# Turning normed blocks by transposing DMAs instead of TensorE in a hybrid decoder layer

## The diff under test

The 16 prompt blocks of the second norm and the first norm's 8 blocks of tiles 2 and 3 are no longer turned by TensorE. SyncE issues a transposing DMA for each, from the normed block in SBUF to the turned one in SBUF, and VectorE then multiplies the turned block in place by the norm's weight, two pairs after the scaling for `x` and at new places for `h`. Waits of ScalarE that guard the normed blocks' buffers now name the DMA. Some small matmuls on the identity (`warm`) are put at the start, and the turning of the pooling weights comes one pair earlier.

```diff
-XTURN = ({2: 0, 4: 1, 5: 2, 6: 3},) + 2 * ({2: 0, 3: 1, 5: 2, 6: 3},)
+XTURN = ({2: 0, 4: 1, 5: 2, 6: 3},) + 2 * ({3: 0, 4: 1, 6: 2, 7: 3},)
 XSTAT = ({1: 0, 3: 1, 4: 2, 5: 3},) + 2 * ({1: 0, 2: 1, 4: 2, 5: 3},)
...
 # TensorE
+            def warm(n):
+                for _ in range(n):
+                    e.matmul(bank(4)[:, 0:128], lhsT=ident[:, :], rhs=ident[:, :], start=True, stop=True)
...
-                        if p == 2:
+                        if p == 1:
                             turn_pool()
...
-                    if t >= 2 and p < 2:
-                        turn(f"h{t - 2}_{p + 2}", 6 + p)
-                    if t < 3 and p in XTURN[t]:
-                        i = XTURN[t][p]
-                        turn(ahead(t, i), 6 if t == 0 else 6 + i % 2)
+                    if t == 0 and p in XTURN[t]:
+                        turn(ahead(t, XTURN[t][p]), 6)
...
-                    if i >= 2:
-                        turn(f"h{t}_{i - 2}", 6 + i % 2)
-                    elif t == 3:
-                        turn(f"h2_{i + 2}", 6 + i % 2)
...
-                    if H == 0 and j < 2:
-                        turn(f"h3_{j + 2}", 6)
...
             e.wait_ge(*made_ident())
+            warm(40)
             for i in range(4):
                 turn(f"x0_{i}", 6 + i % 2)
+                warm(10)
...
 # ScalarE, before it overwrites a normed block's buffer
-                    e.wait_ge(*turned_ps(f"{name[0]}{m // 4}_{m % 4}"))
+                    before = f"{name[0]}{m // 4}_{m % 4}"
+                    if name[0] == "h":
+                        e.wait_ge(*l_turn[m % 3](before))
+                    else:
+                        e.wait_ge(*(turned_ps if m < 8 else l_turnx[m % 3])(before))
...
 # VectorE, turn(name)
+                if name not in ("hs", "x0s") and (name[0] == "h" or seq(name) >= 8):
+                    e.wait_ge(*(l_turn if name[0] == "h" else l_turnx)[seq(name) % 3](name))
+                    e.tensor_tensor(out=to, in0=to, in1=cst_sb[:, g:g + 8].unsqueeze(2).to_broadcast([128, 8, n]),
+                                    op=ALU.mult).then_inc(*turned.now(name))
+                    return
...
 # VectorE, in_proj(t)
-                    if t >= 2 and p < 2:
-                        turn(f"h{t - 2}_{p + 2}")
+                    if t >= 2 and p in (0, 1, 3):
+                        turn(f"h{t - 2}_{(1, 2, 0, 3)[p]}")
...
 # VectorE, out_proj(t)
-                    if i >= 2:
-                        turn(f"h{t}_{i - 2}")
-                    elif t == 3:
-                        turn(f"h2_{i + 2}")
+                    if t < 3 and i == 3:
+                        turn(f"h{t}_0")
+                    elif t == 3 and i < 3:
+                        turn(f"h2_{i + 1}")
...
 # VectorE, up_proj(H)
-                    if H == 0 and j in (1, 2):
-                        turn(f"h3_{j + 1}")
+                    if H == 0 and 1 <= j <= 4:
+                        turn(f"h3_{j - 1}")
...
 # SyncE
+            def turn(t, i):
+                n = 4 * t + i
+                name = f"h{t}_{i}"
+                if n == 0:
+                    e.wait_ge(*d_new_s(0))
+                e.wait_ge(*h_scaled(name))
+                e.dma_start_transpose(out=h2T[:, :, n * 128:(n + 1) * 128], in_=HB[n % 3]).then_inc(*l_turn[n % 3].now(name))
+
+            def turn_x(t, i):
+                n, name = 4 * t + i, f"x{t}_{i}"
+                if i == 0:
+                    e.wait_ge(*in_mm(t - 2, "gb", 3))
+                e.wait_ge(*scaled(name))
+                e.dma_start_transpose(out=hT[t % 2][:, :, i * 128:(i + 1) * 128], in_=normed(name)).then_inc(*l_turnx[n % 3].now(name))
...
+            turn_x(2, 0)
             for i in range(3):
+                turn_x(2, i + 1)
                 load_xn(f"x3_{i}")
...
                     spill(t, i)
+                    if i > 0:
+                        turn(t, i - 1)
                     if t < 3 and i > 0:
                         load_xr(t + 1, i - 1)
+                turn(t, 3)
                 if t < 3:
                     load_xr(t + 1, 3)
                 if t == 0:
                     store_small_states()
                     load_xn("x3_3")
+                    for i in range(4):
+                        turn_x(3, i)
```

More of the change, by code:

```diff
@@ L229, in build_nc @@
         l_xr = [sig(f"l_xr{i}", 16) for i in range(4)]
+        l_turn = [sig(f"l_turn{i}", 16) for i in range(3)]
+        l_turnx = [sig(f"l_turnx{i}", 16) for i in range(3)]
         l_xd = [sig(f"l_xd{i}", 16) for i in range(NXD)]
@@ L330, in turn @@
                 placed[("turn", name)] = b
-                e.wait_ge(*(h_scaled if name[0] == "h" and name != "hs" else scaled)(name))
+                e.wait_ge(*scaled(name))
                 if ("turn", b) in emptied:
@@ L548, in stats @@
                     else:
-                        e.wait_ge(*turned_ps("x3_3"))
+                        for i in range(1, 4):
+                            e.wait_ge(*l_turnx[(12 + i) % 3](f"x3_{i}"))
                 elif name == "ys":
-                    e.wait_ge(*turned_ps("x3_3"))
+                    for i in range(1, 4):
+                        e.wait_ge(*l_turnx[(12 + i) % 3](f"x3_{i}"))
                 elif name in ("h0_0", "h0_1"):
@@ L654, in in_proj @@
                 for p, pair in enumerate(PAIRS):
+                    if t == 1 and p == 2:
+                        wp_scaled()
                     if t < 3 and p in XSTAT[t]:
@@ L661, in in_proj @@
                     if t == 1:
-                        if p == 2:
-                            wp_scaled()
-                        elif 3 <= p <= 6:
+                        if 3 <= p <= 6:
                             fold(p - 3)
@@ L709, in tap0 @@
                     elif q == 2:
-                        e.wait_ge(*turned_ps("h3_3"))
+                        e.wait_ge(*l_turn[0]("h3_3"))
+                        e.wait_ge(*l_turn[1]("h3_1"))
                     else:
@@ L830, in turn @@
                         to = hT[t % 2][:, :, i * 128:(i + 1) * 128]
-                        if t >= 2 and i == 0:
-                            e.wait_ge(*in_mm(t - 2, "gb", 3))
-                    else:
-                        if name == "h0_0":
-                            e.wait_ge(*d_new_s(0))
+                    else:
                         to = h2T[:, :, seq(name) * 128:(seq(name) + 1) * 128]
+                if name not in ("hs", "x0s") and (name[0] == "h" or seq(name) >= 8):
[3 more added lines that the diff above has]
+                    return
                 e.wait_ge(*turned_ps(name))
```

## What the kernel has to compute

```python
h = rmsnorm(x, norm_mix)                       # x: (B, T, 1024), T = 2048 per prompt
u, gb, gc, v = split(h @ w_in, 4)              # 512 channels each
a = per_group(trailing_means(u) - u) @ w_pool * pool_scale    # windows 2, 4, 8, 16
b = gb * causal_conv3(gc * v)
x = x + concat(a, b) @ w_out
h = rmsnorm(x, norm_ffn)
up = causal_conv3(h @ w_up) + bias             # 2 * 2816 channels
val, gate = split(up, 2)
x = x + (silu(gate) * val) @ w_down
y = rmsnorm(x, norm_final)                     # also the new states
```

## Baseline

| what | before |
|---|---|
| median of 3 runs | 700.8 us |
| the profiled execution's own time | 701.29 us |
| its span on the slowest core | 699.6 us |
| TensorE busy, share of the span | 675.2 us, 97% |
| VectorE busy | 446.3 us, 64% |
| ScalarE busy | 323.7 us, 46% |
| GpSimd busy | 190.1 us, 27% |
| chain that ended last | TensorE 89%, DMA 9%, ScalarE 1% |

### One profiled run, no edit

The page is one execution under the profiler, slowest core; times in us unless marked ns, Lnnn a source line. Parts: engine busy times, 40 slices in busy tenths (PEclk is TensorE's granted clock), DMA queues, the critical chain, the costliest instruction groups (busy, mean ns, idle before and its releaser), DMA issues.

```text
span 699.6 us, 11587 instructions; the slowest of 8 cores (696.1 to 699.6 us)
## 1 busy us (share of the span) xinstructions
PE 675.2 (97%) x3704; PEld 322.3 (46%) x3704; DVE 446.3 (64%) x595; ACT 323.7 (46%) x631; POOL 190.1 (27%) x286
## 2 busy tenths in 40 slices
PE   2999899999999999999999999999999999999996
PEld 1454445444455445444444444444444444444442
DVE  4496857866656988888886132247777777733233
ACT  4364646454377666656655120125545545422112
POOL 3278302305101453543433000003434242320000
PEclk9999999999999999999999999999999999999999
DMA  8998636042986988864346033225444533002421
GB/s 189 199 212 226 186 135 214 0 162 90 172 271 183 154 148 140 151 107 89 60 68 121 6 135 121 101 110 106 76 78 73 86 65 61 1 3 88 145 99 61
DMA packets 23064, 82.08 MB, mean 117 GB/s; under 512 B 2955, under 2 KB 3467, under 8 KB 22749
## 3 DMA queue, kind: packets, MB, share of 16 engines
q0 software_dynamic: 9504, 35.26, 30.2%
q1 hardware_dynamic: 13357, 45.81, 19.4%
q10 hardware_dynamic: 144, 0.26, 0.1%
HBM read 98.19 MB, written 18.40 MB: 167 GB/s over the span
## 4 chain that ended last, share of the span: by engine, by line
PE 89%; DMA 9%; ACT 1%; POOL 0%; issue 0%; SPq 0%; DVE 0%; DVEq 0%; ACTq 0%; POOLq 0%
PE PS L322 53%; PE PS L404 30%; DMA slots<-w_str 5%; DMA regX<-xp 4%; PE PS L453 2%; PE PS L335 2%; PE PS L486 1%; POOL slots L1103 0%; PE PS L380 0%; SPq L1286 0%; ACT hbuf L556 0%; ACT hbuf L769 0%; ACT slots L780 0%; DVE slots L1048 0%; DVE regY L859 0%
## 5 line engine op out<-in xcount | busy, mean ns | idle before, releaser
L322 PE MATMUL PS<-h2T,slots 128*128 128x512 bf16 x1408 | 307.9, 379 | 0.0
L322 PEld LDWEIGHTS PS<-h2T,slots 128*128 128x128 bf16 x1408 | 136.2, 98 | 160.5
L715 ACT ACTIVATE regZ<-PS,cst_sb 128x1024 f32<-128x1024 f32 x88 | 106.0, 1204 | 124.0 <-PE PS L322 123.7
L993 DVE SCALAR_TENSOR_TENSOR regZ<-PS,cst_sb,regZ 128x1024 f32<-128x1024 f32 x88 | 112.9, 1283 | 51.0 <-ACT regZ L726 19.4
L404 PE MATMUL PS<-regY,regX 128*128 128x512 bf16 x660 | 144.6, 379 | 0.0
L1240 POOL TENSOR_TENSOR regX<-regZ 128x1024 bf16<-128x1024 f32 x44 | 87.7, 1993 | 190.2 <-ACT regZ L731 190.2
L322 PE MATMUL PS<-regY,slots 128*128 128x512 bf16 x512 | 116.8, 384 | 1.5 <-DVE regY L838 1.5
L998 DVE SCALAR_TENSOR_TENSOR regZ<-PS,cst_sb,regZ 128x1024 f32<-128x1024 f32 x88 | 113.0, 1284 | 6.7 <-DVE regZ L993 0.4
L404 PEld LDWEIGHTS PS<-regY,regX 128*128 128x128 bf16 x660 | 64.6, 98 | 79.5
L322 PEld LDWEIGHTS PS<-regY,slots 128*128 128x128 bf16 x512 | 49.5, 99 | 58.0 <-issue 4.5
L556 ACT ACTIVATE hbuf<-slots 128x1024 bf16<-128x1024 f32 x15 | 15.9, 1057 | 118.6 <-DVE slots L1032 118.6
(11 more groups left out here) (121 smaller groups left out, 486.3 us busy)
## 6 DMA issues: line engine op xcount, KB each, us to landing
slots<-w_str POOLq DMA_DIRECT2D x52, 512.0 KB, 6.4
regX<-xp SPq DMA_DIRECT2D x32, 512.0 KB, 5.0
x1d<-regX SPq DMA_DIRECT2D x16, 512.0 KB, 2.9
slots<-x1d SPq DMA_DIRECT2D x16, 512.0 KB, 3.3
yp<-slots SPq DMA_DIRECT2D x15, 512.0 KB, 2.8
regY<-w_down POOLq DMA_DIRECT2D x11, 512.0 KB, 7.1
regX<-w_out POOLq DMA_DIRECT2D x2, 1024.0 KB, 20.5
stf_sb<-st_ffn SPq DMA_DIRECT2D x1, 704.0 KB, 6.0
```

What stands on the lines that cost most here:

```text
L322: ins = e.matmul(out, lhsT=w[:, k, half * 128:(half + 1) * 128], rhs=rhsT[:, k, cols], start=k == 0, stop=k == 7)
L715: e.activation(out=t[:, h, 2:1026], in_=unit(where("up", H, j, h)), func=AF.Identity, scale=cc(C_FW + 3 * c), bias=cc(C_FB + c)).then_inc( ...
L993: e.scalar_tensor_tensor(out=t[:, h, 1:1025], in0=unit(u), scalar=cc(C_FW + 3 * c + 1), in1=t[:, h, 1:1025], op0=ALU.mult, op1=ALU.add).th ...
```

## Timing with the edit

The kernel now needs 0.65% more time.

The changed kernel takes 705.55 us (median of 3 runs, 705.06 to 705.86) against 700.8 us: the ratio is 1.0065, with a 95% interval of 1.0051 to 1.0079. It is slower by 0.65%, where 688 us was forecast. Comparisons leave disturbed runs out, which keeps between five and nine executions of each experiment and two of the seventh.

A forecast was written before the change was run, and what follows sets the result against it. TensorE was taken to bound the kernel where the change acts. From 700.8 us, 14.0 for the removed transposes came off and 1.5 for late DMAs was added: about 688 us, range 683 to 699 us.

The forecast's parts named there:

- 192 x 73 ns is 14.0 us, all on the path: 24 blocks of eight transposes leave TensorE's queue at 73 ns each, shortening the run by 14.0 us.
- VectorE, busy 51.55 of 70 us, was taken to have room: From 105 to 175 us TensorE, busy 69.97 of 70 us, bounds the kernel; VectorE is busy only 51.55.
- VectorE keeps its 24 multiplications: VectorE's scaling of the turned blocks, source now in SBUF instead of PSUM: no gain counted.
- The transposing DMA was taken to land inside 7 us: Each of 24 DMAs of 256 KB lands within about two pairs of projections; 1.5 us charged for a few late ones.
- Who waits: At the 24 transposing DMAs, VectorE waits for them in its own order; no other engine's wait was named.
- The strongest way to the other side: DMAs need about 10 us, VectorE stands still 3 us per block: about 730 us; chance of slower by over 0.2%: 0.18.
- The warming matmuls: 70 small matmuls at the start fall mostly into the wait for the first rows; nothing counted.

The follow-up runs named there:

- the seventh: Changed kernel without turned blocks or transposing DMAs, VectorE multiplying 8 instead of 1,024 columns in the eight first-norm blocks: ratio 0.9889, 693.0 us.

## Review

### Why the prediction was wrong

The main cause, outright: TensorE was full in these stages, but VectorE and ScalarE ran so close behind it that most of the time taken from TensorE came back as its waits for them; what was left of the gain was smaller than what the transposing DMAs cost. With the 24 blocks' transposes dropped, no DMA put in their place and nobody waiting, the kernel took 0.9958 of the time before, a gain of 2.9 us: from in_proj(1) to the third up group TensorE had 9.5 us less to do on the median core and stood idle 7.7 us instead of 1.2. With the 24 DMAs issued but not waited for it took 0.9987 (2.0 us more, roughly), and with the waits, as the change is, 1.0065 (5.5 us more; 11.9 us idle). From -2.9 us, 2.0 and 5.5 lead to the 4.6 us (0.65%) by which the change is slower.

- **"192 x 73 ns is 14.0 us, all on the path."** This step failed. The price was nearly right: stages in which nothing else came up lost 62 ns a transpose, which makes 12.0 us. "All on the path" was wrong. Busy 69.97 of 70 us shows that TensorE had work waiting, not that the others could keep up with a faster TensorE. In_proj(1) took 32.5 us before and 34.2 us without its 32 transposes and without any DMA for them. There TensorE waited for VectorE's products and gates and ScalarE's copies: it stood idle 4.1 us on the median core, against 1.1 before. Taking eight of VectorE's multiplications away as well gave 4.9 us at once (0.9889 of the time before); putting all of them, and the pooling weights, in their old places gave nothing (0.9954). So VectorE's work counts, and its new order is not the cause.
- **VectorE, busy 51.55 of 70 us, was taken to have room.** That share hid the order of work. VectorE waits in order for a square sum of ScalarE (2.95 us at one place, in the kernel without turned blocks), then makes the product that frees TensorE's PSUM. A wait in that list reaches TensorE even where VectorE is idle a quarter of the time.
- **VectorE keeps its 24 multiplications, and their new source in SBUF was counted as no gain.** It was a loss. On the median core the 24 took 29.1 us before, 32.1 in the changed kernel and 33.4 with the turning dropped, because some of them slow down beside GpSimd (last section). What this costs the kernel was not tried apart; it is one candidate for in_proj(1) growing beyond its old length, and a part of what taking the eight away gave back.
- **The transposing DMA was taken to land inside 7 us, with 1.5 us charged for late ones.** Half right. The median was 4.0 us for the first norm's blocks and 5.6 for the second's, and 3.0 us on a quiet queue. But the first one of tile 2, issued behind five loads of 512 KB, took 9.0 us, and those of the second norm up to 8.1. The charge of 1.5 us for late ones was too small: the waits cost 5.5 us, the fall of the clock included, and the traffic about 2.
- **Who waits.** The prediction looked at VectorE alone. ScalarE waited as well, 5.3 us on the slowest core, until one of three buffers was turned and free, in out_proj(3) and at the start of the first up group. With six buffers that wait is gone there and the group falls from 12.3 to 10.0 us (before: 8.4). Issuing tile 2's DMAs ahead of the loads took in_proj(1) from 37.6 to 34.8 us. With both the kernel took 0.9992 of the time before, so even then the change only breaks even; VectorE still waited 3.7 us for late blocks of the second norm.
- **The clock** was not in the sum. After the stall near 84 us, 16 matmuls took 6.35 us instead of 3.45; every core of the changed kernel shows a granted clock below 1.00 between 80 and 230 us. From in_proj(1) to the third up group it was 0.977 on the median core, worth up to 4.3 us of 182.9; before, and with the transposes dropped, it was 1.000. By this estimate some half of what the DMAs cost came through the clock.
- **The strongest way to the other side**, transposing DMAs of about 10 us, named the right direction and one of the two mechanisms. Its 730 us assumed that all 24 come late; on the slowest core VectorE waited for four.
- **The warming matmuls**, counted as nothing, go with about 1 us: the first pair of projections takes 4.3 us instead of 6.2, and in_proj(1) begins at 55.7 instead of 56.8 us. They were not tried alone.

What stays open: after VectorE's relief some 4 us of the 12.0 are still missing, 2 of them in in_proj(1). ScalarE's square sums, the rows of x that reach it late and the slower multiplications were not tried apart.

### What to carry to other kernels

A full engine is not the only limit. Before moving work off it, look at how soon the engines next to it would hold it up: a run that simply drops the work, with no replacement, gives the ceiling of the change (here 2.9 us where the busy time promised 12 to 14), as long as the other engines stay as they are: with less work for VectorE it was 7.8 us. Where a transfer replaces work inside an engine's ordered list, ask of every engine that waits for it, also through a buffer to be reused, what stands behind the wait, and issue the transfer ahead of bulk loads on the same queue.

### What the runs showed of the hardware that was not expected

A transposing DMA of 256 KB held SyncE itself for 1.23 us at best, and for 4.26 us where five loads had been issued just ahead of it, so that what stands behind it in SyncE's list starts later. The plain 512 KB transfers from 60 to 226 us held it for 0.32 to 1.71 us, most of them for less than 0.6. The 24 of them raise the packets from 23,064 to 48,407 and the queue's share of the DMA engines from 19.4% to 24.9%. That is 5.5% of some 700 us, 38 us, or, as an estimate that puts all of it down to them, 1.6 us of all 16 engines for each.

The multiplication by the norm's weight, with both inputs in SBUF instead of one in PSUM, is as fast alone and slower in company. These are its times in the kernel before and in the changed one (min/median/max, ns):

```profile
L838 DVE TENSOR_TENSOR h2T<-PS,cst_sb x16: 1208/1213/1217, 107.1 to 235.3; 128x1024 bf16<-128x1024 bf16 x16
```

```profile
L842 DVE TENSOR_TENSOR h2T<-h2T,cst_sb x16: 1214/1218/2085, 115.3 to 255.1; 128x1024 bf16<-128x1024 bf16 x16
```

Without the DMAs one of them took as long while GpSimd was adding (start, length):

```profile
74.90 4.42 POOL L1198 TENSOR_TENSOR regY<-regY 128x518 f32<-128x518 f32 x3 [0.20 <-POOL regY L1198]
...
76.37 2.06 DVE L843 TENSOR_TENSOR regY<-regX,cst_sb 128x1024 bf16<-128x1024 bf16 x1
```

The Trainium skill, "SBUF — State Buffer", section "SBUF: two separate sides", says that a VectorE instruction with two SBUF inputs and a GpSimd instruction that reads SBUF exclude each other on a shared pair of ports. This trace agrees, with 2.06 us beside GpSimd's additions against a median of 1.22. Over the eight cores of that kernel 39 of the 192 multiplications took more than 1.3 us (up to 2.09), and each of the 39 overlapped a GpSimd instruction; none of the other 153 did. Before, with one input in PSUM, 48 of 192 overlapped one and none took more than 1.22 us.
